# Order of transfers, column-wise rows, and where the compression's small products stand

### What does this kernel compute?

```python
c_act = jax.nn.silu(c)
mod = c_act @ ada_w + ada_b                    # 12288 numbers: sh1, sc1, g1, sh2, sc2, g2
u = rms_norm(h, norm_mix_g) * (1.0 + sc1) + sh1
proj = u @ w_in                                # split into q, k, v of four attentions

def compress(t, w1, w2, pos_emb):              # one of the four: 15 blocks of 32 tokens
    ch = t.reshape(B, n_chunk, NSA_CMP_STRIDE, G, dh)
    blk = jnp.concatenate([ch[:, r:r + n_cmp] for r in range(ratio)], axis=2)
    blk = (blk + pos_emb[:, None, :]).transpose(0, 1, 3, 2, 4).reshape(B, n_cmp, G, NSA_CMP_LEN * dh)
    return jax.nn.gelu(blk @ w1) @ w2
...
m = rms_norm_2(mem, mem_norm_g)                # the second block's memory
mk, mv = jnp.split(m @ w_mem_kv, 2, axis=-1)
```

### Which lines change?

The memory rows are loaded first on SyncE's queue, and the memory's weight units wait for both halves of them. The normalised memory is made in eight column pieces instead of two token rows, so that the transposes of TensorE take it by column pieces (the counts of `norm_ready` grow by six). The first three whole adaLN pieces and the two copies of `cmp_w1` are issued when `w_in` units are done, not when the early pieces are used, and the memory product is saved ahead of them. The 256 small products are issued as eight runs of 32, behind the units (2, 2) to (4, 1); what hangs on them (GELU, the second product, its copies) moves to later positions. The 50 half pieces keep their number; four of them move from the steps 46 to 49 to the steps 5, 13, 21 and 33, and one table and the save of `g` come later among them.

```diff
-MID_PIECE = {n: 2 * N_WHOLE + n for n in range(8 * N_MID - 2 * N_WHOLE)}
+MID_AT = sorted([*range(46), 5, 13, 21, 33])
...
 @ sync
+            sp.dma_start(mem_x[:, 1], A["mem"][P:SEQ]).then_inc(s_["mem_in1"], 16)
             sp.dma_start(vec[:], A["vec"][:, 0:vec.shape[1]]).then_inc(s_["vec_in"], 16)
             sp.dma_start(cst[:], A["const"]).then_inc(s_["const_in"], 16)
-            sp.dma_start(mem_x[:, 1], A["mem"][P:SEQ]).then_inc(s_["mem_in1"], 16)
+            sp.wait_ge(s_["mem_in1"], 16)
+            sp.wait_ge(s_["mem_in"], 16)
...
 @ gpsimd
-            pool.wait_ge(s_["norm_ready"], 4)
-            for b in range(3):
-                pool.wait_ge(s_["early_used"], len(EARLY) - 3 + b)
-                whole(b)
             pool.wait_ge(s_["acc_free"], FIRST_ACC["mem"] + 4 + 2)
             pool.dma_start(mem_dram, arena[:, 8192:8192 + TT * D]).then_inc(s_["mem_saved"], 16)
+            pool.wait_ge(s_["norm_ready"], 10)
+            pool.wait_ge(s_["early_used"], len(EARLY))
+            pool.wait_ge(s_["unit_done"], 4)
+            whole(0)
+            pool.wait_ge(s_["unit_done"], 5)
             pool.wait_ge(s_["tr_ready"], 16)
             for v in range(2):
                 nc.gpsimd.dma_start(cmp_w1[v * DH:v * DH + DH], A["cmp_w1"]).then_inc(s_["w1_in"], 16)
+            for b in range(1, 3):
+                pool.wait_ge(s_["unit_done"], 5 + b)
+                whole(b)
...
-            pool.wait_ge(s_["cmp_hidden"], 1)
+            pool.wait_ge(s_["cmp_hidden"], 8)
             half(2 * N_WHOLE)
-            pool.wait_ge(s_["piece_used"], N_WHOLE - 1)
-            nc.gpsimd.dma_start(arena[:, 12288:12288 + a], A["tabs"][:, 0:a]).then_inc(s_["tabs_in1"], 16)
-            g_save(0)
             pool.wait_ge(s_["piece_used"], N_WHOLE)
             for i in range(2 * N_WHOLE + 1, 8 * N_MID):
+                if i == 2 * N_WHOLE + 6:
+                    nc.gpsimd.dma_start(arena[:, 12288:12288 + a], A["tabs"][:, 0:a]).then_inc(s_["tabs_in1"], 16)
+                if i == 2 * N_WHOLE + 18:
+                    g_save(0)
...
 @ tensor
-            pe.wait_ge(s_["norm_ready"], 2)
-            transposes(xn, KT // 2)
+            for c in range(2):
+                pe.wait_ge(s_["norm_ready"], 2 * c + 2)
+                transposes(xn, KT // 4, 4 * c)
...
-            def cmp_hidden():
-                pe.wait_ge(s_["w1_in"], 32)
-                pe.wait_ge(s_["blk_ready"], 4)
-                for v in range(2):
-                    for l in range(CMP_LEN):
-                        for g in range(2):
+            def cmp_hidden(part):
+                if part == 0:
+                    pe.wait_ge(s_["w1_in"], 32)
+                    pe.wait_ge(s_["blk_ready"], 4)
+                v, e = divmod(part, 4)
+                for l in range(8 * e, 8 * e + 8):
+                    for g in range(2):
...
-                    if (pos, q) == (2, 2):
-                        cmp_hidden()
+                    if (2, 2) <= (pos, q) <= (4, 1):
+                        cmp_hidden(4 * pos + q - 10)
...
+                    if (pos, q) == (6, 2):
                         pe.wait_ge(s_["gelu_ready"], 1)
...
 @ vector
-            scale_tokens(mem_x)
+            scale_columns(mem_x, rstd)
...
-            beside = {(2, 1): blocks, (2, 3): fox_logits, (3, 1): gelu_in, (3, 3): fox_logs, (4, 0): gelu_out}
+            beside = {(2, 1): blocks, (2, 3): fox_logits, (3, 3): fox_logs, (5, 0): gelu_in, (5, 3): gelu_out}
...
-                if n in MID_PIECE:
-                    half_piece(MID_PIECE[n])
+                for k, at in enumerate(MID_AT):
+                    if at == n:
+                        half_piece(2 * N_WHOLE + k)
```

More of the change, by code:

```diff
@@ L1007, in pe_block2 @@
             pe.wait_ge(s_["acc_free"], FIRST_ACC["c_q"] + 1)
-            woven(xn, lambda c: pe.wait_ge(s_["norm_ready"], 12 + 2 * c + 2), END1)
+            woven(xn, lambda c: pe.wait_ge(s_["norm_ready"], 18 + 2 * c + 2), END1)
             split_product("c_q", 1)
@@ L1941, in _ @@
                 if b in (9, 12, 15):
-                    if b == 9:
-                        pool.wait_ge(s_["early_used"], len(EARLY))
                     tables(b // 3 - 1)
@@ L2100, in _ @@
             read_mem(1)
-            act.wait_ge(s_["norm_ready"], 4)
+            act.wait_ge(s_["norm_ready"], 10)
             copy(c_mid, c_start).then_inc(s_["c_row"], 1)
@@ L2149, in _ @@
                           .then_inc(s_["gate_exp"], 1)
-                    if (pos, q) == (3, 0):
-                        act.wait_ge(s_["cmp_hidden"], 1)
+                    if (pos, q) == (4, 3):
+                        act.wait_ge(s_["cmp_hidden"], 8)
                         for g in range(2):
@@ L2159, in _ @@
                         nc.scalar.activation(fe[:], fe[:], ACT.Ln, bias=1.0).then_inc(s_["f_ln"], 1)
-                    if (pos, q) == (3, 3):
+                    if (pos, q) == (5, 2):
                         act.wait_ge(s_["cmp_exp_in"], 3)
@@ L2167, in _ @@
                             .then_inc(s_["crow_ready"], 1)
+                    if (pos, q) == (7, 0):
                         act.wait_ge(s_["cmp_out"], 1)
@@ L2400, in _ @@
                 if u < 2:
+                    pe.wait_ge(s_["norm_ready"], 2 * u + 6)
                     transposes(xn, KT // 4, 8 + 4 * u)
                 if u == 11:
-                    pe.wait_ge(s_["norm_ready"], 4)
+                    pe.wait_ge(s_["norm_ready"], 10)
                 if u in (11, 13, 15):
                     transposes(xn, KT // 4, 2 * (u - 11))
-            def cmp_hidden():
-                pe.wait_ge(s_["w1_in"], 32)
-                pe.wait_ge(s_["blk_ready"], 4)
-                for v in range(2):
-                    for l in range(CMP_LEN):
-                        for g in range(2):
-                            r = slice(g * DH, g * DH + DH)
-                            ins = nc.tensor.matmul(psum[0:DH, OB + g, v * 16:v * 16 + N_CMP], cmp_w1[r, v, l],
-                                                   blk[r, v, l], start=(l == 0), stop=(l == CMP_LEN - 1))
+            def cmp_hidden(part):
[5 more added lines that the diff above has]
+                    for g in range(2):
+                        r = slice(g * DH, g * DH + DH)
+                        ins = nc.tensor.matmul(psum[0:DH, OB + g, v * 16:v * 16 + N_CMP], cmp_w1[r, v, l],
+                                               blk[r, v, l], start=(l == 0), stop=(l == CMP_LEN - 1))
                 ins.then_inc(s_["cmp_hidden"], 1)
@@ L2629, in _ @@
                         keep_warm(z_hi, 22)
-                        woven(xn, lambda c: pe.wait_ge(s_["norm_ready"], 4 + 2 * c + 2), g)
+                        woven(xn, lambda c: pe.wait_ge(s_["norm_ready"], 10 + 2 * c + 2), g)
                     elif v >= 4:
```

### What does the profiler show before the change?

One profiled execution on the slowest core, in us unless ns is written; L12 is line 12 of the kernel. 1 busy time (PEld: TensorE's weight loads), 2 busy tenths in 40 slices (PEclk: granted clock), 3 DMA queues, 4 the chain that ended last, 5 costly groups with the idle time before them and its releaser, 6 DMA issues.

```text
span 2497.6 us, 34619 instructions
## 1 busy us (share of the span) xinstructions
PE 2454.3 (98%) x14941; PEld 1994.9 (80%) x14941; DVE 1520.5 (61%) x1744; ACT 1018.1 (41%) x1253; POOL 121.0 (5%) x222
## 2 busy tenths in 40 slices
PE   7999999999999999999999999999999999999999
PEld 3479978877888888888888888878888777777887
DVE  4677768887655555444445747446954454557764
ACT  2133335564443333433434444543643333334332
POOL 1100111110000000000000000010000000000000
PEclk9998999999999999999999999999999999999999
DMA  9997986665566666555556644466554333336654
GB/s 406 421 356 291 366 299 235 224 233 219 211 227 236 234 236 230 198 215 201 194 194 225 244 152 169 165 230 213 205 196 176 132 134 128 136 136 228 255 183 169
DMA packets 85818, 555.75 MB, mean 223 GB/s; under 512 B 9831, under 2 KB 10007, under 8 KB 27425
## 3 DMA queue, kind: packets, MB, share of 16 engines
q1 hardware_dynamic: 56400, 403.26, 44.4%
q0 software_dynamic: 29264, 150.27, 16.3%
HBM read 537.75 MB, written 12.61 MB: 220 GB/s over the span
## 4 chain that ended last, share of the span: by engine, by line
PE 85%; DVE 7%; DMA 5%; issue 1%; ACT 1%; POOL 0%; SPq 0%; DVEq 0%; ACTq 0%
PE psum L2315 40%; PE psum L1051 26%; PE psum L2332 5%; DMA arena<-in_ada_early 4%; PE psum L2563 2%; PE psum L2560 2%; PE psum L2296 1%; DMA weights<-in_loads 1%; DVE arena L2716 1%; PE psum L1253 1%; DVE unit_low L2706 1%; DVE unit_low L2972 1%; PE psum L1260 1%; PE psum L1262 1%; PE psum L2477 1%
## 5 line engine op out<-in xcount | busy, mean ns | idle before, releaser
L1982 ACT ACTIVATE unit_high<-weights 128x1024 fp32r<-128x1024 f32 (+1 forms) x509 | 720.0, 1428 | 1055.8 <-PE psum L2315 596.3
L2706 DVE TENSOR_TENSOR unit_low<-weights,unit_high 128x2048 fp32r<-128x2048 f32 x219 | 501.6, 2291 | 471.9 <-ACT unit_high L1982 471.8
L1465 DVE TENSOR_TENSOR unit_low<-weights,unit_high 128x1024 fp32r<-128x1024 f32 x240 | 289.5, 1221 | 171.3 <-ACT unit_high L1982 170.9
L2315 PE MATMUL psum<-unit_high,z_high 128*128 128x512 f32 x1152 | 288.9, 393 | 3.5 <-ACT z_high L2031 1.6
L2315 PE MATMUL psum<-unit_high,z_low 128*128 128x512 f32 x1152 | 285.5, 390 | 0.0
L2315 PE MATMUL psum<-unit_low,z_high 128*128 128x512 f32 x1152 | 285.1, 390 | 0.2 <-DVE unit_low L2706 0.2
L1051 PE MATMUL psum<-unit_high,z_high 128*128 128x512 f32 x960 | 272.5, 401 | 0.0
L1051 PE MATMUL psum<-unit_low,z_high 128*128 128x512 f32 x960 | 266.6, 395 | 1.3 <-DVE unit_low L1465 1.3
L1051 PE MATMUL psum<-unit_high,z_low 128*128 128x512 f32 x960 | 266.5, 395 | 0.0
L2315 PEld LDWEIGHTS psum<-unit_high,z_high 128*128 128x128 f32 x1152 | 215.5, 189 | 48.3 <-ACT z_high L2031 1.9
L2315 PEld LDWEIGHTS psum<-unit_low,z_high 128*128 128x128 f32 x1152 | 216.3, 188 | 45.4 <-DVE unit_low L2706 0.7
(11 more groups left out here) (443 smaller groups left out, 2780.6 us busy)
## 6 DMA issues: line engine op xcount, KB each, us to landing
weights<-in_loads SPq DMA_DIRECT2D x380, 1024.0 KB, 4.7
arena<-in_ada_early POOLq DMA_DIRECT2D x32, 1024.0 KB, 12.3
h<-in_loads POOLq DMA_DIRECT2D x33, 512.0 KB, 4.6
xn<-in_loads POOLq DMA_DIRECT2D x32, 512.0 KB, 5.5
arena<-in_loads POOLq DMA_DIRECT2D x15, 1024.0 KB, 7.7
arena<-in_loads POOLq DMA_DIRECT2D x17, 512.0 KB, 4.5
h<-in_loads POOLq DMA_DIRECT2D x8, 1024.0 KB, 7.8
gates_kept<-h POOLq DMA_DIRECT2D x12, 512.0 KB, 3.4
```

Source lines behind the costliest of these rows:

```text
L1465: ins = V.tensor_tensor(ring_lo[:, g % RING, c], ring[:, g % RING, c], unit_hi[:, g % 2, c].bitcast(F32), ALU.subtract)
L1982: return nc.scalar.activation(out_, in_, ACT.Copy, scale=scale)
L2315: ins = mm(psum[:, bank + m, 0:width], xk[:, m * P:(m + 1) * P], w[:, k, 0:width], start=(first and i % 8 in (0, 4) and part == 0), stop=( ...
L2706: V.tensor_tensor(ring_lo[:, g % RING], ring[:, g % RING], unit_hi[:, g % 2].bitcast(F32), ALU.subtract)\
```

### How fast was the old version?

| | before |
|---|---|
| median of three runs | 2505.85 us |
| the profiled execution | 2499.43 us |
| its span in the profile | 2497.6 us |
| TensorE busy | 2454.3 us (98%) |
| VectorE busy | 1520.5 us (61%) |
| ScalarE busy | 1018.1 us (41%) |
| moved by DMA | 555.75 MB, 223 GB/s on average |

### Did it help?

The kernel now needs 0.85% less time.

| | before | after |
|---|---|---|
| median, four runs each | 2505.92 us | 2484.01 us (2481.48 to 2487.45) |
| ratio to before, 95% interval | | 0.9915 [0.9898, 0.9932] |
| the profiled execution | 2499.43 us | 2487.45 us |
| its span in the profile | 2497.6 us | 2485.7 us |
| its mean granted clock | 0.994 | 0.996 |

The two profiled executions differ by 12.0 us only: the one before lies 6.5 us under its median, and the one after is the slowest of its four, 3.4 us above its median; the other three were granted 0.999 of the clock. So the stages are read from the traces and the total from the runs.

The account below looks back on a forecast made before the run. TensorE's work was taken to bound the first 270 us, apart from two places where it stops or slows. Terms 4.3 + 1.0 + 4.8 - 1.0 = 9.1 us took 2505.85 to about 2496.5 us, range 2490 to 2502.

Parts of the forecast that it names:

- the two mechanisms that it priced: First 270 us: weight transfers sharing DMA engines make TensorE wait 4.3 us; the run of 256 small products runs at lower clock.
- The pieces moved within attention and the later tables I take as neutral.: Attention: moving the pieces there and issuing the tables later was taken to change nothing, so no time was priced.
- the change acts in the first 270 us: Whole kernel: the change was taken to act only in the first 270 us, where TensorE's work sets the end.
- The wait of 4.3 us and 1.0 us of lower clock go, 5.3 us.: 184 to 190 us: with weight units first, TensorE's 4.3 us wait and the lower clock after it, 1.0 us, go.
- The reading that this unit shared the engines with three adaLN pieces: First wait: the 19.84 us weight transfer shares engines with three 1 MB pieces, the memory save and two compression-weight copies.
- The eight runs keep the clock up, 4.8 us.: 256 small products and next unit: eight runs of 32 between full units keep the clock up, saving 2.5 + 2.3 us.
- The start loses 1 us, since the constants queue behind the memory rows.: Start: constants queue behind 1 MB of memory rows and weight units wait for both memory halves; 1 us loss.
- If each small run pulled the clock down, 2520 us.: Slower case: each small run halves the clock for the next unit, eight losing some 3 us each; slower had chance 0.05.

### Why was the prediction wrong?

The direction and, in the main, the two mechanisms that it priced were right; the sum was less than half of the measured gain, since one step left out a stage.

The step that failed is: "The pieces moved within attention and the later tables I take as neutral." With it fails the sentence that the change acts in the first 270 us. These moves are worth about as much as all that was priced. With the table, the save of the gate row and the half pieces of the attention put back as they were, the kernel takes 2492.76 us; with the save alone put back, on the same chip, it takes 2484.59 us, 8.2 us less. Against the kernel before, the ratio is 0.9963 [0.9950, 0.9975] with the attention put back and 0.9915 [0.9898, 0.9932] with the whole change.

The main cause of the measured outcome is thus the same at three places: TensorE stood still for work that could come later, 4.3 us at the first `w_in` units, 4.1 us at the start of attention and 2.2 us at its end, and the clock fell after each stand. At the first two a weight unit shared the DMA engines with transfers that were not needed yet; at the third TensorE waited for VectorE behind two half pieces of modulation. Each wait came back when its part was put back. With the first whole pieces, the save of the memory product and the two copies of `cmp_w1` in their old order the kernel takes 2489.7 us and TensorE stands 6.3 us; with the table and the save of the gate row early it takes 2489.36 us and TensorE stands 7.4 us; with the half pieces in their old steps too it takes 2492.76 us and the wait of 2.2 us at the end is back. With the change it is 2484.01 us. Which of the pieces, the save of the memory product and the copies makes the first wait, and whether the table alone makes the second, was not tried apart.

The rows for this step were there to be read: the waits of TensorE from 0 to 420 us in the kernel before hold the 4.1 us on ScalarE's copy at the start of attention. I did not connect it with the moved table, although the 4.3 us that I did price have the same mechanism: the weight unit took 19.84 us there and 14.79 us at the start of attention. The Trainium skill's page "DMA: Bandwidth & Descriptors" (section "Issuing engines are not separate DMA queues") says that transfers started by different engines run in the end on the same 16 DMA engines and interleave. The trace agrees: SyncE's weight units, 4.7 us in the median, took 14.79 us in the kernel before beside GpSimd's table, its save of the gate row and two half pieces, and 5.9 us at the same place after the change, beside two half pieces alone.

Step by step, where a gain of a trace is that in the start of the same weight unit (units 0 to 31 are the dense part):

- *The wait of 4.3 us and 1.0 us of lower clock go, 5.3 us.* Right, and somewhat small: the trace gains 6.4 us between units 6 and 12. A part of the missing 1.1 us may lie in the stretch of the wait itself, whose clock of 0.88 was not counted. The reading that this unit shared the engines with three adaLN pieces was not right: the last of them, issued at 154.62 us, landed 9.8 us later, and the unit was issued at 166.94; the save of the memory product and the copies of `cmp_w1` were under way.
- *The eight runs keep the clock up, 4.8 us.* The mechanism was right, the size was not: the clock reads 1.00 throughout, but the stage gains 3.3 us, and 0.3 us when the products stand in one run again, with the clock at 0.50. The split has a price that was left out: the eight runs take 8.3 us together, 1.5 and not 2.5 us less than the single run's 9.86, and a unit between them takes 5.95 us, against 5.77 behind them. In the whole time the kernel with one run (2485.26 us) can't be told from the change.
- *The start loses 1 us, since the constants queue behind the memory rows.* Mis-sized, and the reason did not hold: the traces with the new start are 2.0 to 4.0 us late at unit 6, but with the old order put back the kernel is still 2.1 us late and takes 2483.04 us. It is not the clock either: two of the traces lose none there and are 2.0 and 2.3 us late. What makes the loss was not settled; the column pieces and the later split were not tried apart.
- *If each small run pulled the clock down, 2520 us.* It did not.

The forecast of 9.1 us (its stated time, 2496.5 us, lies 0.3 us below what its terms give) fits the 9.55 us that the kernel gains with the attention put back (2502.31 to 2492.76), but in part by luck: the first term came out too small, the second and the loss at the start the other way, and the trace of that kernel gains 6.6 us.

The rest of the 21.9 us is spread from run to run: the two traces differ by 12.0 us, the kernel before having been profiled 6.5 us below its median and the one after 3.4 us above. Some of it may be the chip. On the chips of the experiments the kernel before took 2501.86 and 2502.31 us, and the kernels nearest to the change, with the old order at the start and with the save of the gate row early, 18.8 and 17.7 us less. The granted clock there was 0.992 to 0.995 for the kernel before and 0.996 to 0.999 for the kernels with parts put back, whichever part it was. Fewer stands mean fewer falls; that is argued from the places where the clock fell, and was not isolated.

### What carries over to other kernels?

When a change moves transfers, list for each moved one the weight unit that shared the DMA engines with it, and read the next wait of TensorE behind that unit; do this in every stage that the diff touches, not only where its name points. A bulk load that is needed much later belongs behind the loads that are needed next, and optional work of an engine belongs away from the last steps of a stage, where another engine waits for its end. A short stand of TensorE was paid twice here at all three places, once as the wait and once as the lower clock after it, so price both. And splitting a run of small work has a price of its own at each seam.

### What did the runs show of the hardware?

A TensorE that stood for some microseconds came back at the lower clock: after 2.96 us on VectorE's split in the kernel after, the clock reads 0.87 and then 0.62 (stretches view: length, busy PE PEld DVE ACT POOL, PEclk, DMA share, GB/s).

```profile
118.00:124.00 6.00, 2.37 (x9) 0.90 (x8) 5.68 (x9) 0.63 (x2) 0.54 (x2) 0.87 1.02 423
124.00:131.00 7.00, 7.00 (x14) 3.47 (x15) 5.91 (x6) 5.11 (x5) 1.06 (x2) 0.62 1.00 418
```

That clock was lost in a stage where the change won nothing. Behind the first 20 us the eight traces have ten stands of 2.1 to 7.4 us, and at each of them, or within 2.1 us of its end, the clock fell. Shorter ones went either way: a stand of 1.6 us, at one and the same wait in all eight, was followed by a lower clock in five; one of 1.9 us at the start of attention, with the save of the gate row early, was not.

A busy TensorE can lose the clock too. In the kernel before it is busy for all of 208 to 223 us, across the single run of 256 small products, and the clock reads 0.94, 0.50 and 0.54 in the three stretches of 5 us, while runs of 32, 1.04 us each, leave it at 1.00.

```profile
208.00:213.00 5.00, 5.00 (x168) 5.00 (x168) 4.21 (x4) 1.72 (x1) 0.53 (x1) 0.94 1.02 370
```

The small products take 32.5 ns each (1.04 us for 32). The Trainium skill's page "TensorE: Matmul & The Clock Gate" (section "Wait — 56ns, not 53.3ns?") states that matmuls never start closer than about 25 ns, however few columns they have. The trace differs: by their recorded starts in the kernel before, the two products of a pair, one on each half of the 128 rows, begin 7 ns apart, and a pair follows the other after 59 ns at 2.4 GHz and after 107 ns at 1.2 GHz. The measurement decides: only the mean of 29 ns lies above that figure.
